# Attention queries turned once, with the negated maxima turned in one product and spread over ten operand rows by VectorE

## The edit

The second turn of the queries goes away. For A, the stacked queries now hold the rounded part and the remainder, the stacked keys are copied out of the turned bank with the rounded part twice, and the second key operand holds the remainders beside 64 rows of ones. ScalarE copies the turned rounded queries into the second query operand, between the exponentials. The negated maxima go into ten columns of an otherwise zero tile (`neg_max`), which one product turns into ten rows; VectorE multiplies these by the identity, spread over tokens, so that row t holds the maxima of token tile t and zeros elsewhere, and the rows of ones add them up. For B the rows are written beside the queries, which the first turn left in place. The scores wait for VectorE's first two spreads.

```diff
-        "qst": {u: sb(f"q_stack{u}", [P, T, P], F32R) for u in "AB"},
-        "qst2": sb("q_stackA2", [P, T, P], F32R)}
+        "qst": {u: sb(f"q_stack{u}", [P, T, P], F32R) for u in "AB"}}
...
     if u == "A":
         if fresh(u, h):
             act.copy(ks[:, :, 0:w], k[:, :, :])
-        act.copy(qs[:, :, w:2 * w], q[:, :, :])
...
-    q_lo = att["qst2"][:, :, 0:w] if u == "A" else qs[:, :, w:2 * w]
+    q_lo = qs[:, :, w:2 * w]
...
+        mst = sb("neg_max", [P, 2, P], F32R)
...
-        m_cols = {A: qst2[:, :, HEAD_DIM], B: qst[B][:, :, 3 * B_QK]}
+        m_row0 = {A: HEAD_DIM, B: 3 * B_QK}
+        m_cols = {u: mst[:, x, m_row0[u]:m_row0[u] + T] for x, u in enumerate((A, B))}
+        m_rows = {A: qT2, B: qT[B]}
...
-                elif i < PREP_MAX or i >= PREP_LAST:
-                    g = i - (PREP_Q if i < PREP_MAX else PREP_LAST)
-                    src = qst2 if u == A and i >= PREP_LAST else qst[u]
+                elif i < PREP_MAX:
+                    g = i - PREP_Q
                     for t in range(4 * g, min(4 * g + 4, T)):
-                        mm = pe.matmul(bank[:, (t - 4 * g) * P:(t - 4 * g + 1) * P], src[:, t, :], per["ident_r"][:, :],
+                        mm = pe.matmul(bank[:, (t - 4 * g) * P:(t - 4 * g + 1) * P], qst[u][:, t, :], per["ident_r"][:, :],
                                        start=True, stop=True)
+                elif i == PREP_LAST:
+                    mm = pe.matmul(bank[:, 0:P], mst[:, p % 2, :], per["ident_r"][:, :], start=True, stop=True)
...
-                if i == 0 and c == 0:
-                    wait_read(pe, prep_use(p, PREP - 1))
+                if i == 0:
+                    pe.wait_ge(s["a_mrow"], 2 * p + 1 + c)
+                if i == PROMPT_AT:
+                    wait_read(pe, prep_use(p, PREP_LAST))
+                if u == A and i == 0 and c == 0:
+                    pe.wait_ge(s["a_qhi2"], 3 * (h + 1))
...
-                        mm = pe.matmul(out, kT2[:, keys], qT2[u][:, q], start=False, stop=True)
+                        mm = pe.matmul(out, kT2[:, keys], qT2[:, q], start=False, stop=True)
                     else:
-                        mm = pe.matmul(out, kT[u][:, keys], qT2[u][:, q], start=True, stop=True)
+                        mm = pe.matmul(out, kT[u][:, keys], qT[u][:, q], start=True, stop=True)
...
+                if u == A:
+                    act.copy(kT[u][0:HEAD_DIM, cols], bank[0:HEAD_DIM, :])
+                    act.copy(kT[u][HEAD_DIM:P, cols], bank[0:HEAD_DIM, :])
+                    ins = act.copy(kT2[0:HEAD_DIM, cols], bank[HEAD_DIM:P, :])
...
-                    g = i - PREP_LAST
-                    cols = slice(g * NB, min((g + 1) * NB, TOK))
-                    ins = act.copy(qT2[u][:, cols], bank[:, 0:cols.stop - cols.start])
...
+            def second_q(p, g):
+
+                cols = slice(g * NB, min((g + 1) * NB, TOK))
+                wait_read(act, prep_use(p, PREP_Q + g))
+                act.copy(qT2[0:HEAD_DIM, cols], qT[A][0:HEAD_DIM, cols]).then_inc(s["a_qhi2"], 1)
...
                 dve.tensor_reduce(m_cols[u][:, 0:TS], nmx[:, 0:TS, :], AX_X, ALU.min).then_inc(s["a_nm"], 1)
+                dve.wait_ge(s["a_work"], worked(p, PREP_LAST))
+                rows, bank = slice(m_row0[u], P), wk[prep_use(p, PREP_LAST) % WORK_BANKS]
+                for g in range(3):
+                    t0, t1 = 4 * g, min(4 * g + 4, T)
+                    n = (rows.stop - rows.start, t1 - t0, P)
+                    dve.tensor_tensor(m_rows[u][rows, t0 * P:t1 * P].rearrange("r (t p) -> r t p", p=P),
+                                      bank[rows, 0:P].unsqueeze(1).broadcast_to(n),
+                                      per["ident"][rows, rows.start + t0:rows.start + t1].unsqueeze(2).broadcast_to(n),
+                                      ALU.mult).then_inc(s["a_mrow" if g < 2 else "a_wkdve"], 1)
```

More of the change, by code:

```diff
@@ L828, in _ @@
                 blockdiag(t)
-            pool.wait_ge(s["a_ones"], 4)
+            pool.wait_ge(s["a_ones"], 2)
             split_lo(pool, s, att, "A", 0)
@@ L873, in _ @@
             do = Chain(dve, s["g_dve"])
[L875 to L879, removed]
+            dve.memset(att["kst"]["B"][:, :, 3 * B_QK:].bitcast(F32), 1.0).then_inc(s["a_ones"], 1)
+            dve.memset(att["qst"]["B"][:, :, 3 * B_QK:].bitcast(F32), 0.0).then_inc(s["a_ones"], 1)
             dve.memset(st[:, :, 0, :], 0.0).then_inc(s["g_zero"], 1)
@@ L955 @@
 UNITS = 2 * A_HEADS
-PREP = 30
+PREP = 28
+SECOND_Q_AT = 4, 6, 7
 PREP_Q, PREP_MAX, PREP_LAST = 3, 6, 27
@@ L1064, in sb @@
             return ctx.enter_context(nc.sbuf_tensor(name, shape, dt))
-        v, kst, qst, qst2 = att["v"], att["kst"], att["qst"], att["qst2"]
+        v, kst, qst = att["v"], att["kst"], att["qst"]
         kT = {u: sb(f"kT{u}", [P, KEYS], F32R) for u in (A, B)}
@@ L1070, in attention_block @@
         qT = {u: sb(f"qT{u}", [P, TOK], F32R) for u in (A, B)}
-        qT2 = {u: sb(f"qT2{u}", [P, TOK], F32R) for u in (A, B)}
+        qT2 = sb("qTA2", [P, TOK], F32R)
+        mst = sb("neg_max", [P, 2, P], F32R)
         pr = sb("probs", [P, NPB, DEC_SEQ])
@@ L1123, in attention_block @@
         place = {x: n for n, x in enumerate(uses)}
-        by_act = {n for n, (kind, p, i) in enumerate(uses) if kind == "prep" and (i < PREP_Q or i >= PREP_LAST)}
+        by_act = {n for n, (kind, p, i) in enumerate(uses) if kind == "prep" and i < PREP_Q}
         act_count, work_count = [0], [0]
@@ L1331, in stand @@
                 bank = wk[prep_use(p, i) % WORK_BANKS]
-                if i < PREP_Q:
-                    cols = slice(i * NB, (i + 1) * NB)
-                    ins = act.copy(kT[u][:, cols], bank[:, :])
-                    if u == A:
-                        ins = act.copy(kT2[0:HEAD_DIM, cols], bank[0:HEAD_DIM, :])
-                else:
-                    g = i - PREP_LAST
-                    cols = slice(g * NB, min((g + 1) * NB, TOK))
-                    ins = act.copy(qT2[u][:, cols], bank[:, 0:cols.stop - cols.start])
+                cols = slice(i * NB, (i + 1) * NB)
+                if u == A:
+                    act.copy(kT[u][0:HEAD_DIM, cols], bank[0:HEAD_DIM, :])
+                    act.copy(kT[u][HEAD_DIM:P, cols], bank[0:HEAD_DIM, :])
+                    ins = act.copy(kT2[0:HEAD_DIM, cols], bank[HEAD_DIM:P, :])
+                else:
+                    ins = act.copy(kT[u][:, cols], bank[:, :])
                 ins.then_inc(s["a_wkact"], 1)
+            def second_q(p, g):
+                cols = slice(g * NB, min((g + 1) * NB, TOK))
+                wait_read(act, prep_use(p, PREP_Q + g))
+                act.copy(qT2[0:HEAD_DIM, cols], qT[A][0:HEAD_DIM, cols]).then_inc(s["a_qhi2"], 1)
             def exps(p, i):
@@ L1365, in run_unit @@
                                     stand(nxt, x)
-                        if i == LAST:
-                            for x in range(PREP_LAST, PREP):
-                                stand(nxt, x)
+                        if i in SECOND_Q_AT and of_unit(nxt)[0] == A:
+                            second_q(nxt, SECOND_Q_AT.index(i))
                     if p == NORM_AT[1] and i == MIDDLE:
@@ L1374, in run_unit @@
                         split_hi(act, s, att, u, h + 1)
-            for i in range(PREP):
-                if i < PREP_Q or i >= PREP_LAST:
-                    stand(0, i)
+            for i in range(PREP_Q):
+                stand(0, i)
+            for g in range(PREP_MAX - PREP_Q):
+                second_q(0, g)
             for p in range(UNITS):
@@ L1389, in maxima @@
                     dve.wait_ge(s["a_work"], worked(p, i))
-                    dve.tensor_copy(qT[u][:, cols], wk[prep_use(p, i) % WORK_BANKS][:, 0:cols.stop - cols.start]
+                    rows = slice(0, P if u == A else 3 * B_QK)
+                    dve.tensor_copy(qT[u][rows, cols], wk[prep_use(p, i) % WORK_BANKS][rows, 0:cols.stop - cols.start]
                                     ).then_inc(s["a_wkdve"], 1)
@@ L1482, in last_adds @@
                     ins.then_inc(s["a_last"], 1)
-            dve.memset(kT2[HEAD_DIM:, :].bitcast(F32), 0.0).then_inc(s["a_out"], 1)
+            dve.memset(mst[:, :, :].bitcast(F32), 0.0).then_inc(s["a_out"], 1)
             dve.wait_ge(s["a_out"], 1)
-            dve.memset(kT2[HEAD_DIM:HEAD_DIM + 2, :].bitcast(F32), 1.0)
+            dve.memset(kT2[HEAD_DIM:, :].bitcast(F32), 1.0)
             maxima(0)
@@ L1839 @@
         + ["a_ones", "a_rawA", "a_rawB", "a_vA", "a_vB", "a_splitA", "a_splitB", "a_pv", "a_work", "a_wkdve", "a_wkact",
-           "a_nm", "a_exp", "a_scores", "a_out", "a_rs", "a_hiA", "a_hiB", "a_add", "a_last", "a_sum"]
+           "a_nm", "a_mrow", "a_qhi2", "a_exp", "a_scores", "a_out", "a_rs", "a_hiA", "a_hiB", "a_add", "a_last", "a_sum"]
```

## What the kernel has to compute

```python
def gqa_attention(q, k, v):                       # A
    s = jnp.einsum('bkgqd,bksd->bkgqs', qb, k).astype(jnp.float32) * scale
    p = jax.nn.softmax(s, axis=-1).astype(v.dtype)
    return jnp.einsum('bkgqs,bksd->bkgqd', p, v)

def diff_attention(q, k, v, lam):                 # B
    s1 = jnp.einsum('bhqd,bhsd->bhqs', qb[..., :B_QK_DIM], k1) * scale
    s2 = jnp.einsum('bhqd,bhsd->bhqs', qb[..., B_QK_DIM:], k2) * scale
    a = jax.nn.softmax(s1, axis=-1) - lam32 * jax.nn.softmax(s2, axis=-1)
    return jnp.einsum('bhqs,bhsd->bhqd', a.astype(v.dtype), v)
```

## The kernel as it stood

| what | us |
|---|---|
| time, median of 3 runs | 2261.11 (2258.74 to 2262.06) |
| profiled execution, its span | 2259.2 |
| busy in the whole span: TensorE, VectorE, ScalarE, GpSimd | 2053.9, 1391.6, 867.4, 942.3 |
| stretch of 470 us in attention of the second layer: TensorE, VectorE, ScalarE, GpSimd busy | 455.5, 368.8, 243.4, 364.4 |
| granted TensorE clock in that stretch | 0.99 |

### Profiler output for the unedited kernel

How to read it: one execution, slowest core, us unless ns; L and a number is a source line. 1 busy time by engine, 2 the same in 40 slices (tenths; PEclk the granted TensorE clock), 3 DMA queues, 4 the chain that set the end, 5 groups by cost and what they waited for, 6 DMA issues and landing times. The chain is left out here.

```text
span 2259.2 us, 29209 instructions
## 1 busy us (share of the span) xinstructions
PE 2053.9 (91%) x10801; PEld 1440.5 (64%) x10801; DVE 1391.6 (62%) x2320; ACT 867.4 (38%) x1804; POOL 942.3 (42%) x498
## 2 busy tenths in 40 slices
PE   3899999879999999979938999998799999999798
PEld 1688988645555555538717889886455555555386
DVE  1777200496788788877508772004967887888774
ACT  1532311533555555442115223115345555554421
POOL 0311210134888788840003113102358887887400
PEclk8999999988999999989969999999899999999899
DMA  7332321100001111023374323211101101110343
GB/s 282 130 108 73 89 77 54 36 24 26 19 18 26 27 20 20 15 104 120 107 272 131 112 73 91 79 46 36 42 11 20 20 21 27 20 20 14 112 119 105
DMA packets 188759, 154.99 MB, mean 69 GB/s; under 512 B 125181, under 2 KB 152257, under 8 KB 186561
## 3 DMA queue, kind: packets, MB, share of 16 engines
q1 hardware_dynamic: 185424, 152.56, 22.3%
q10 hardware_dynamic: 3184, 0.47, 0.1%
HBM read 114.58 MB, written 38.42 MB: 68 GB/s over the span
## 5 line engine op out<-in xcount | busy, mean ns | idle before, releaser
L1188 POOL TENSOR_TENSOR prob_sums<-prob_sums,probs 128x1024 f32<-128x1024 f32 x246 | 586.4, 2384 | 72.2 <-ACT probs L1353 43.8
L1353 ACT ACTIVATE probs<-scores 128x512 f32<-128x512 f32 x672 | 360.8, 604 | 374.5 <-PE scores L1246 158.6
L567 POOL TENSOR_TENSOR w_lo<-w_stage,w_hi 128x512 fp32r<-128x512 f32 (+2 forms) x112 | 132.2, 1211 | 758.9 <-ACT w_hi L477 758.8
L1404 DVE TENSOR_REDUCE neg_max_parts<-work 128x1 f32<-128x512 f32 (+1 forms) x640 | 395.9, 684 | 67.4 <-PE work L1226 62.0
L418 PE MATMUL z_acc<-w_hi,h_hi 128*128 128x512 f32 (+1 forms) x640 | 238.5, 373 | 13.1 <-DVE h_lo L586 10.8
L418 PE MATMUL z_acc<-w_lo,h_hi 128*128 128x512 f32 (+1 forms) x640 | 235.6, 368 | 0.0
L418 PE MATMUL z_acc<-w_hi,h_lo 128*128 128x512 f32 (+1 forms) x640 | 235.4, 368 | 0.0
L675 DVE SCALAR_TENSOR_TENSOR oc<-h_tr,oc 128x512 f32<-128x512 f32 x10 | 6.4, 692 | 331.1 <-ACT oc L525 331.1
L418 PE MATMUL z_acc<-h_hi,w_hi 128*128 128x512 f32 (+1 forms) x480 | 173.3, 361 | 0.0
L418 PE MATMUL z_acc<-h_hi,w_lo 128*128 128x512 f32 (+1 forms) x480 | 172.4, 359 | 0.0
L418 PE MATMUL z_acc<-h_lo,w_hi 128*128 128x512 f32 (+1 forms) x480 | 172.1, 359 | 0.0
(11 more groups left out here) (239 smaller groups left out, 3687.3 us busy)
## 6 DMA issues: line engine op xcount, KB each, us to landing
w_stage<-in_w_in SPq DMA_DIRECT2D x80, 256.0 KB, 3.0
mod_w<-in_w_mod SPq DMA_DIRECT2D x16, 1024.0 KB, 14.6
z_scratch<-z_out SPq DMA_DIRECT2D x60, 256.0 KB, 2.0
cv<-u_scratch SPq DMA_DIRECT2D x20, 512.0 KB, 6.3
mod_w<-in_w_mod SPq DMA_DIRECT2D x16, 512.0 KB, 21.1
u_scratch<-z_out SPq DMA_DIRECT2D x32, 256.0 KB, 2.0
out_y_sample<-y_tiles SPq DMA_DIRECT2D x16, 512.0 KB, 5.1
q_rawA<-z_scratch SPq DMA_DIRECT2D x16, 320.0 KB, 4.2
```

Of the source, the lines that this page charges most:

```text
L567: pool.tensor_tensor(w_lo[:, n % RING, 0:cols], stage[:, n % STAGES, 0:cols], w_hi[:, n % RING, 0:cols].bitcast(F32), ALU.subtract).then_i ...
L1188: ins = pool.tensor_tensor(a, a, pr[:, n % NPB, :], ALU.add)
L1353: act.activation(pr[:, n % NPB, c * NB:(c + 1) * NB], sc[m % SCORE_BANKS][:, :], ACT.Exp, scale=SCALE[u]).then_inc(s["a_exp"], 1)
L1404: dve.tensor_reduce(dst, src, AX_X, ALU.max, negate=True).then_inc(s["a_wkdve"], 1)
```

## Forecast, written ahead of the run

The prediction took TensorE to set attention's pace (455 of 470 us busy in the second layer), with VectorE's loop exceeding some norm units. Unit terms gave about +8 us per layer, +16 together: 2277 us, range 2244 to 2293.

## On the chip

Change in run time: +0.54%.

| kernel | median us | ratio to the kernel before (95% interval) |
|---|---|---|
| before, timed beside it | 2261.59 | 1 |
| changed | 2273.82 | 1.0054 (1.0042 to 1.0066) |

The changed kernel is 0.54% slower, some 12 us in the two layers together. TensorE's waits in attention of the second layer show where they lie. First the kernel before; the columns are what waited and for whom, us in total, how often, and the longest wait.

The account below looks back on a forecast made before the run.

Parts of the forecast that it names:

- Main cause: Attention units with norm: spreads wait for TensorE's product at unit's end, so norm, reciprocal and output come 2 to 5 us later.
- The saving on TensorE: Turning the queries again: ten products holding TensorE 1.26 us become one of about 0.13; 0.8 to 1.1 us gained per unit.
- The spreads: Added to VectorE in each attention unit: three spreads of 0.69 + 0.69 + 0.41, about 1.8 us.
- The norm's length behind the spreads: Branch C's norm step, ahead of the reciprocal in ten units per layer, counted at 4.7 us in VectorE's loop.
- VectorE's loop as the limit: VectorE's loop, 22.2 us without norm, becomes 29.1 with spreads, wait and norm, beyond the unit's 26.68: two units +2.4.
- ScalarE's copies: In attention, ScalarE's lighter copies lie off the path; no time was counted for them.
- The sum: All attention units added up: about +8 us per layer, +16 together, giving 2277 us.
- The listed terms: Units per layer: two +2.4, two +1.2, one +0.5, three A-score +1.9, two about 0, six without norm -0.8 us.
- The other side: Norm and late reciprocal hide behind work-bank slack: all 32 units keep 0.8 to 1.1 us, about 2230 us; faster 0.24.

## Looking back

### Why the prediction was right in sign and size, and where its steps missed

**Main cause.** The change makes VectorE's norm step for branch C stand behind the spreads, which wait for a TensorE product at the end of a unit. VectorE is idle for 2.4 to 3.3 us just before, and the norm used to run there. So the reciprocal of the column sums starts late, and in the second layer TensorE waits 13.3 us for the banks that the reciprocal frees (none before) and 2.9 us for the output (0.3 before). Moving the norm step ahead of that wait, with all work kept, cut the 13.3 us to 0.6 and took the changed kernel from 2273.82 to 2260.06 us, level with the kernel before (1.0001, 0.9992 to 1.0011). The waits for the output stayed at 2.9 us there, and with the norm left out too, so the norm's place does not make them. Delaying the norm alone in the kernel before, without any spread, made that one 0.98% slower (2284.14 us). The forecast was 2277 us by this mechanism, the reciprocal 2 to 5 us later; the time is 2273.82 us, and in a B-score unit with a scaling step the reciprocal followed the column sums by 3.2 us where it had followed them by 1.2.

**The saving on TensorE.** Forecast: 0.8 to 1.1 us per unit without interference. TensorE did get past the turn 1.0 us earlier (1.26 us before, 0.26 after), but in the second layer units without norm work came out only 0.3 to 0.8 us shorter. With the norm left out everywhere, B-score units were 0.36 us and A-score units 0.67 us shorter than the kernel before without norm. In such a B-score unit TensorE got 1.0 us ahead and then lost 0.33 us to a wait for the output, 0.22 to one for a maximum, and some 0.27 at the next column sums to one for GpSimd's additions: the spreads (1.65 us), the reciprocal (3.36 us) and the output are one chain behind TensorE's product. The gain per unit was over-sized.

**The spreads.** Forecast: 1.8 us for the three. Measured: 1.65. Right.

**The norm's length behind the spreads.** Forecast: up to 4.7 us, taken from the place where it stood. Measured: 1.4 us in most units, at most 1.8. The step that failed is to carry a duration to another moment. In the old place GpSimd was at work:

```profile
1964.00 4.88 POOL L1188 TENSOR_TENSOR prob_sums<-prob_sums,probs 128x1024 f32<-128x1024 f32 x2 [0.64 <-ACT probs L1353]
1968.84 2.00 POOL L1055 TENSOR_TENSOR q_stackA<-q_rawA,q_stackA 128x640 fp32r<-128x640 f32 x1
```

These are GpSimd's lines in the kernel before. Its operations end at 1968.88 and 1970.84; the two norm operations of that unit, of 2.76 and 1.93 us, end at 1969.43 and 1971.39, each 0.55 us after one of them. In the new place GpSimd waits for exponentials:

```profile
1979.18 1.54 POOL L1051 TENSOR_TENSOR q_stackA<-q_rawA,q_stackA 128x640 fp32r<-128x640 f32 x1
1984.02 2.37 POOL L1184 TENSOR_TENSOR prob_sums<-probs 128x1024 f32<-128x1024 f32 x1 [3.30 <-ACT probs L1361]
```

Between 1980.72 and 1984.02 GpSimd stood idle, and each norm operation took 0.69 us. With the norm moved back ahead of the wait in the changed kernel, a scaling step's two operations took 2.76 and 1.92 us again. The Trainium skill (SBUF — State Buffer, section "SBUF: two separate sides") says that of VectorE and GpSimd whichever starts first holds a shared pair of ports for its whole instruction, and that the other "fully blocks"; VectorE takes part with two inputs from SBUF, against a GpSimd operation that reads SBUF. The ends 0.55 us after GpSimd's agree with it.

**VectorE's loop as the limit.** Forecast: 29.1 us of VectorE work in a B-score unit with a scaling step, beyond the 26.68 us available, so +2.4 us in two units per layer and, with squares in place of the scaling, +1.2 in two more. Wrong: in the second layer all four grew by about 0.85 us, and VectorE was still idle for 2.4 us before the spreads at the end of such a unit. In the first layer two grew by 0.86 us and two by 1.44 and 1.87; in these two the granted clock fell, to 0.66 and 0.69 over 5 us behind the wait. What failed is the step from a full loop to a unit's length; the waits for single banks set it. With the norm only delayed in the kernel before, and no spreads to fill the loop, such units grew by 1.2 us, with waits of 0.7 us for the bank and 0.3 for the output.

**ScalarE's copies.** Forecast: lighter and off the path. Wrong in one unit per layer, which grew by 3.2 us where 0.5 was forecast. There the keys of a new head are copied out, in nine copies 0.59 us apart where six stood 0.47 apart, ahead of the exponentials. In the changed kernel the late reciprocal stands over them (one wait of 2.56 us), and TensorE's granted clock then fell to 0.66 over 10 us. Leaving out the third copy there kept the 2.56 us and shortened the unit by 1.4 us in one layer and 0.2 in the other; the kernel took 2268.15 us, 1.0037 of the kernel before against 1.0054, with intervals that overlap. Where the norm was left out as well, the copies showed alone: without the third the unit fell from 32.2 to 29.2 us and the kernel from 2251.05 to 2242.99.

**The sum.** The time came out within 4 us of the forecast because errors cancelled, which is luck: most B-score units with a norm step were forecast too slow, the one of them that is followed by a new key head too fast, and the units without norm too fast. In the second layer five A-score units with norm grew by 0.35 to 0.82 us, where 0 or 1.9 was forecast. The listed terms add up to 8.6 us per layer, where the forecast said about 8; the layers grew by 6.7 and 8.5.

**The other side.** A faster kernel was given a chance if the late reciprocal hid behind slack in the banks. The slack was there, but short: in a B-score unit of the kernel before the reciprocal ended 0.7 us before TensorE needed its bank. By the spreads alone, with the norm left out, it came 0.6 us later behind the column sums, and that slack hid it; with the norm behind the spreads it came 2.0 us later.

### What to carry to other kernels

When an operation gets a new wait in an in-order queue, look at everything that stands behind it: work that filled an idle time for nothing now comes after the wait, on the path. Move such filler ahead of the new wait first; here that one move was worth 0.5%. And take a duration from a place with the same neighbours, since the same operation took 0.69 or 2.76 us depending on what GpSimd did.

### What the runs showed of the hardware

- An elementwise operation on VectorE, 128x512 with two inputs from SBUF, took 0.69 us with GpSimd idle and up to 2.85 us beside it; the extra time stands in the operation's own duration, not as a wait.
- After a TensorE wait of 2.56 us, and in another run after waits of 0.68, 1.63 and 0.81 us close together, the granted clock fell for some us (0.66 over 10 us, 0.51 over 5 us), so the wait cost more than its length. Of eight single waits of 1.4 us in the changed kernel six left it at 1.00, and two were followed by 0.66 and 0.69 over 5 us.
- ScalarE's key copies, two of three of which now move rows to other partitions, followed each other every 0.59 us; those of the kernel before, which keep their partitions, every 0.47 us at a longer duration of 0.62 us each. No run separated the move of partitions from the rest, so the cause stays open.
